# Second layer regrouped, copies spread anew, LayerNorm between the layers by token with 20 unread products, constants of the last LayerNorm loaded over value tiles

## The diff under test

The order of the second layer's 80 units is given unit by unit (STREAM): v0 alternates with q0, the first four k0 units with the first half of z. Seven tables are set anew; the 44 copies lie 16 behind units 4 to 15 (22 before), 8 behind z, 4 behind output units, none at the LayerNorm (4 before) and 16 behind units of the second layer (6 before). The landing slots 4 and 5, the cache tiles and the sample mask lie over tensors that the convolution has finished with, and their first loads are issued before the LayerNorm ends. LayerNorm between the layers takes mean and variance with token columns on partitions, spreads them with a product of ones and a diagonal, and TensorE does 6 and 14 products of 128x512 that nothing reads. The output projection's first four units are in the loop with the last heads, and the gates are split into halves; the last LayerNorm uses bn_stats, and its constants are loaded into the tiles. The core of the diff:

```diff
-STEPS = [("v0", 0), ("v0", 1)] + [(b, h) for b in ("q0", "q1", "q2") for h in (0, 1)]
-for h in (0, 1):
-    STEPS += [("k0", 4 * h + j) for j in range(4)] + [(b, h) for b in ("k1", "k2", "v1", "v2")]
-STEPS += [("z", 0), ("z", 1)]
...
+def alternate(heavy, light):
+    return [x for pair in zip(heavy, light) for x in pair]
...
+def whole(b, half):
+    return [(b, half, u) for u in range(4)]
...
+STREAM = alternate(whole("v0", 0), whole("q0", 0)) + alternate(whole("v0", 1), whole("q0", 1))
+STREAM += [x for b in ("q1", "q2") for half in (0, 1) for x in whole(b, half)]
+STREAM += alternate([("k0", j, 0) for j in range(4)], whole("z", 0))
+STREAM += [x for b in ("k1", "k2", "v1", "v2") for x in whole(b, 0)]
+STREAM += [("k0", j, 0) for j in range(4, KC)]
+STREAM += [x for b in ("k1", "k2", "v1", "v2", "z") for x in whole(b, 1)]
+SLOTS = len(STREAM)
+ends = {x[:2]: r for r, x in enumerate(STREAM)}
+STEPS = sorted(ends, key=lambda s: ends[s])
...
 CENTER1_AT = {2: (0, 1), 3: (2, 3), 4: (4,), 5: (5,), 6: (6,), 7: (7,)}
 SHIFT_AT = 7
+PRE = 5
+TOK3 = (C_CTX, C_CTX + P, NY - P)
...
+COPY_AT = {n: 1 + (n >= 12) for n in range(4, U_Z0)} | {n: 1 for n in range(U_Z0, U_OUT0)} \
     | {n: n % 2 for n in range(U_OUT0, U_L1)}
-LN_COPIES = 4
-COPY1_AT = {0, 2, 53, 57, 61, 67}
...
-YTURN_AT = {9: 0, 10: 1}
-PIECE_AT = {r: t for t, r in enumerate((33, 35, 38, 42, 46, 50, 54))}
-KEYS_AT = {3: 1, 5: 1} | {r + 1: 1 for r in list(PIECE_AT)[:-2]}
...
-NEW_AT = 75
-PICK_AT = 77
+COPY1_AT = {1, 5, 9, 55, 57, 59, 61, 70, 73, 76, 77, 78, 79, 80, 81, 83}
...
+YTURN_AT = {2: 0, 3: 1}
+PIECE_AT = {r: t for t, r in enumerate((33, 35, 38, 42, 45, 49, 53))}
+KEYS_AT = {r + 1: 1 for r in list(PIECE_AT)[:-2]}
...
-HEAD_AT = {r: i for i, r in enumerate((46, 49, 52, 54, 56, 58, 60, 62, 66, 69, 72, 74, 75, 76, 77, 78, 79))}
-OUT_TICK = {5: 0, 9: 1, 13: 2}
+NEW_AT = 77
+PICK_AT = 78
+HEAD_AT = {r: i for i, r in enumerate((50, 53, 56, 58, 60, 62, 64, 66, 70, 73, 76, 77, 78, 79, 80, 81, 82, 83))}
+OUT_TICK = {5: 0, 9: 1, 13: 2, 17: 3}
+GB_AT = 76
+OT_AT = {77: 0, 78: 1, 82: 2}
...
+            u_rep = sb("u_rep", [P, 2, GROUPS, NREP], where=lay0)
+            bands = sb("bands", [P, 2, GROUPS, PACKS, IB], where=lay0)
+            acc = sb("acc", [P, 2, NM + NCTX], where=lay0)
+            sg = sb("sg", [P, 2, NX], where=lay0)
...
             mask_p = sb("mask_p_sb", [P, NS], where=lay1)
...
+            for n in range(U_OUT0, U_OUT0 + KC):
+                load_unit(n + LAND)
+                copy_next(COPY_AT[n])
+            load_tiles(1)
+            load_unit(U_L1 + LAND)
+            load_tiles(1)
+            load_unit(U_L1 + LAND + 1)
+            sp.dma_start(mask_s[:, :], d["mask_s"]).then_inc(masks_in, 16)
+            load_unit(U_L1 + LAND + 2)
+            load_unit(U_L1 + LAND + 3)
+            load_unit(U_L1 + LAND + 4)
+            load_unit(U_L1 + LAND + 5)
...
+                if r == GB_AT:
+                    sp.wait_ge(tile_used, NPIECE)
+                    for i, name in enumerate(("norm_g", "norm_b")):
+                        sp.dma_start(tiles[0:NOS, i, 0:D], d[name].to_broadcast([NOS, D])).then_inc(gb_in, 16)
                 if r in COPY1_AT:
                     copy_next(1)
...
+            def stats1():
+                pe.wait_ge(summed, 2 * (KC - 1) - 1)
+                for t, a in enumerate(TOK3):
+                    pe.matmul(B[4][:, 2 * t:2 * t + 2], row_sum[:, a:a + P], ones_d[:, 0:2], start=t == 0, stop=False)
+                pe.wait_ge(res_done, KC)
+                for t, a in enumerate(TOK3):
+                    mm = pe.matmul(B[4][:, 2 * t:2 * t + 2], res[:, KC - 1, a:a + P], ones_d[:, 0:2], start=False, stop=t == 2)
+                mm.then_inc(mean_sum, 1)
+                pe.wait_ge(sq_used, 2 * (KC - 1) - 1)
+                for t, a in enumerate(TOK3):
+                    pe.matmul(B[5][:, 2 * t:2 * t + 2], sq_sum[:, a:a + P], ones_d[:, 0:2], start=t == 0, stop=False)
+                pe.wait_ge(sq_done, 2 * KC)
+                for t, a in enumerate(TOK3):
+                    mm = pe.matmul(B[5][:, 2 * t:2 * t + 2], sq[:, (KC - 1) % 2, a:a + P], ones_d[:, 0:2], start=False, stop=t == 2)
+                mm.then_inc(sq_total, 1)
+            def spread(x):
+                pe.wait_ge(made, 4)
+                pe.wait_ge(diag_done, x + 1)
+                for t, a in enumerate(TOK3):
+                    mm = pe.matmul(B[6 + x][:, a:a + P], ones[:, :], diag[:, x, t, :], start=True, stop=True)
+                mm.then_inc(spread_done, 1)
+            def fill(count):
+                for _ in range(count):
+                    mm = pe.matmul(B[3][:, :], x_hi[:, 0, 0:P], x_hi[:, 1, 0:512], start=True, stop=True)
+                mm.then_inc(filled, 1)
             wait_lo(pe, 0)
...
-            stats(1)
+            stats1()
+            spread(0)
+            fill(FILL[0])
+            spread(1)
+            fill(FILL[1])
...
+                for par in range(2):
+                    out = B[3][:, 0:KC * NQ].rearrange("p (j c q) -> p j c q", j=4, c=2)[:, :, par, :]
+                    mm = pe.matmul(out, so_own[:, par * P:(par + 1) * P], pick[:, :, :], start=True, stop=True)
                 mm.then_inc(pick_done, 1)
...
+            def project_out(x):
+                n, (u, half) = U_OUT + x, divmod(x, 2)
+                if u % 2 == 0 and half == 0:
+                    pe.wait_ge(mids_lo_done, u // 2 + 1)
+                if half == 0:
+                    pe.wait_ge(mid_lo_done, u + 1)
+                if x < 2:
+                    pe.wait_ge(evac, len(STEPS) - (0 if own_banks["z", 1] == (x,) else 1))
+                wait_lo(pe, n)
+                for c in range(2):
+                    k = 2 * u + c
+                    mm = triple(B[half][0:NOS, :], n, None, mid_hi[:, k, :], mid_lo[:, k, :], k == 0, k == KC - 1,
+                                slice(c * HALF, (c + 1) * HALF), True)
+                mm.then_inc(unit_used, 1)
...
-            turn_outputs(0)
-            turn(STEPS[-1])
-            turn_outputs(1)
-            tick(HEADS + 1)
-            turn_outputs(2)
-            project_out(0)
-            project_out(1)
+                if r in OT_AT:
+                    turn_outputs(OT_AT[r])
+            project_out(4)
             turn_outputs(3)
-            project_out(2)
-            project_out(3)
+            project_out(5)
+            project_out(6)
+            project_out(7)
...
+                dve.tensor_tensor(res[:, k, LIVE], res[:, k, LIVE], by[:, LIVE], ALU.add).then_inc(moved, 1)
...
+            def add_ahead(m):
+                dve.wait_ge(mean_out, 3)
+                dve.scalar_tensor_tensor(out=u_in[:, m, LIVE], in0=u_in[:, m, LIVE], scalar=ALPHA, in1=shift[:, LIVE],
+                                         op0=ALU.mult, op1=ALU.add).then_inc(ahead_done, 1)
+            def make_diag(x, row):
+                dve.tensor_tensor(diag[:, x, :, :], ident[:, :].unsqueeze(1).to_broadcast([P, 3, P]),
+                                  tiny[:, row, :].unsqueeze(2).to_broadcast([P, 3, P]), ALU.mult).then_inc(diag_done, 1)
...
+                if m < PRE:
+                    dve.scalar_tensor_tensor(out=res[:, m, LIVE], in0=u_in[:, m, LIVE], scalar=ALPHA, in1=out0_bank(m)[:, LIVE],
+                                             op0=ALU.mult, op1=ALU.add).then_inc(res_done, 1)
+                else:
+                    dve.wait_ge(ahead_done, m - PRE + 1)
+                    dve.tensor_tensor(res[:, m, LIVE], u_in[:, m, LIVE], out0_bank(m)[:, LIVE], ALU.add).then_inc(res_done, 1)
...
+                if m < KC - 1:
+                    for k in CENTER1_AT.get(m, ()):
+                        center(1, k)
+                    if m + 1 >= PRE:
+                        add_ahead(m + 1)
+                    lo(U_OUT0 + 4 + m)
+            dve.wait_ge(consts_in, 48)
+            dve.wait_ge(mean_sum, 4)
+            dve.tensor_scalar(tiny[:, 0, :], B[4][:, 0:6:2], -1.0, 0.0, ALU.mult, ALU.add).then_inc(tiny_done, 1)
+            dve.wait_ge(tiny_done, 1)
+            dve.tensor_tensor(tiny[:, 1, :], tiny[:, 0, :], tiny[:, 0, :], ALU.mult).then_inc(tiny_done, 1)
+            make_diag(0, 0)
+            dve.wait_ge(tiny_done, 2)
+            dve.wait_ge(sq_total, 2)
+            dve.tensor_tensor(tiny[:, 2, :], B[5][:, 0:6:2], tiny[:, 1, :], ALU.subtract).then_inc(var_done, 1)
+            dve.wait_ge(spread_done, 1)
+            move(1, 0)
+            dve.wait_ge(std_done, 2)
+            dve.reciprocal(tiny[:, 4, :], tiny[:, 3, :]).then_inc(tiny_done, 1)
+            dve.wait_ge(tiny_done, 3)
+            make_diag(1, 4)
+            move(1, 1)
+            dve.wait_ge(spread_done, 2)
             scale(1, 0)
             scale(1, 1)
...
+                if r == PICK_AT:
+                    gate_sample(0)
+                if r in OT_AT:
+                    gate_outputs(OT_AT[r])
+                if HEAD_AT.get(r) == HEADS:
+                    gate_sample(1)
```

(96 more changed lines are left out.)

225 lines of the change are left out of this document (79 added, 146 removed).

## The computation

```python
D_MODEL = 1024; SEQ = 512; DEC_SEQ = 8; HEAD_DIM = 64; N_HEADS = 16
GROUPS = ((128, 1), (512, 4), (2048, 16))          # (window, dilation)

def conv_mixer(x, buf, w_in, dw_w, dw_b, ln_g, ln_b, w_out):
    a, gl, z = jnp.split(jnp.einsum('btd,de->bte', x, w_in), 3, axis=-1)
    u_all = jnp.concatenate([buf, a * jax.nn.sigmoid(gl)], axis=1)
    c = layer_norm(causal_depthwise_conv31(u_all, dw_w) + dw_b, ln_g, ln_b)
    return jnp.einsum('bte,ed->btd', jax.nn.silu(c) * jax.nn.silu(z), w_out), u_all[:, -30:]

def dilated_attn_mixer(x, kv_bufs, p0, w_in, w_out):
    h = jnp.einsum('btd,de->bte', x, w_in)         # [q,k,v of 3 groups | z], 10 x 1024 columns
    # per group: window attention at its stride over cache + new rows; the new caches are outputs
    # the groups are merged by a softmax over their log-sum-exp
    return jnp.einsum('bte,ed->btd', o * jax.nn.silu(z), w_out), new_kv

for i in range(2):                                 # layer 0: conv, layer 1: attention
    y = layer_norm(ALPHA * y + mixer(y), norm_g[i], norm_b[i])
```

## The kernel as it stood

| | before |
|---|---|
| time, median of 3 runs | 514.99 us |
| profiled execution, its own time | 517.3 us |
| its span, slowest core (core 6) | 515.5 us |
| granted clock of core 6, mean share | 0.964 |
| TensorE matmul busy | 467.2 us (91%) |
| VectorE / ScalarE busy | 363.7 us (71%) / 202.6 us (39%) |
| moved by the queues | 121.58 MB, mean 236 GB/s |
| chain that ended last | PE 76%, DMA 9%, DVE 8%, ACT 4% |

### Profiler output for the unedited kernel

The page is one execution under the profiler, slowest core; times in us unless marked ns, Lnnn a source line. Parts: engine busy times, 40 slices in busy tenths (PEclk is TensorE's granted clock), DMA queues, the critical chain, the costliest instruction groups (busy, mean ns, idle before and its releaser), DMA issues.

```text
span 515.5 us, 9045 instructions; the slowest of 8 cores (507.8 to 515.5 us)
## 1 busy us (share of the span) xinstructions
PE 467.2 (91%) x3587; PEld 363.8 (71%) x3587; DVE 363.7 (71%) x699; ACT 202.6 (39%) x270; POOL 2.5 (0%) x11
## 2 busy tenths in 40 slices
PE   1999799989999989939998799999999999999872
PEld 1989589958988989917775469665687756556651
DVE  2589958996896887888437996566646765568734
ACT  4541022202325554447233663326425433334542
POOL 0000000000000000001000000000000000000000
PEclk9999899989999989968999999999999999999977
DMA  8997999999867588562999999599895679994410
GB/s 220 309 300 170 239 257 264 254 228 251 258 224 240 158 255 236 194 189 96 260 290 317 277 331 319 167 334 323 289 287 170 173 235 325 279 341 165 150 30 29
DMA packets 34253, 121.58 MB, mean 236 GB/s; under 512 B 6676, under 2 KB 9364, under 8 KB 31844
## 3 DMA queue, kind: packets, MB, share of 16 engines
q1 hardware_dynamic: 34212, 121.02, 78.9%
HBM read 106.20 MB, written 27.34 MB: 259 GB/s over the span
## 4 chain that ended last, share of the span: by engine, by line
PE 76%; DMA 9%; DVE 8%; ACT 4%; issue 3%; SPq 1%; DVEq 0%; ACTq 0%
PE pair L613 39%; PE pair L621 14%; PE pair L637 6%; DMA landing<-w_units 5%; PE pair L762 4%; DVE w_lo L1166 2%; PE pair L870 2%; PE pair L898 2%; DMA u_rep<-u_in 2%; PE pair L815 1%; DMA u_in<-xu 1%; PE pair L872 1%; PE pair L881 1%; ACT w_hi L998 1%; DVE acc L1217 1%
## 5 line engine op out<-in xcount | busy, mean ns | idle before, releaser
L998 ACT ACTIVATE w_hi<-landing 128x1024 fp32r<-128x1024 f32 x120 | 126.1, 1055 | 114.8 <-PE pair L613 55.8
L1166 DVE TENSOR_TENSOR w_lo<-landing,w_hi 128x1024 fp32r<-128x1024 f32 x120 | 145.0, 1219 | 36.7 <-ACT w_hi L998 36.5
L613 PE MATMUL pair<-w_hi,y_hi 128*128 128x512 f32 (+2 forms) x192 | 82.3, 429 | 13.2 <-DVE y_lo L1166 9.5
L613 PE MATMUL pair<-w_hi,y_lo 128*128 128x512 f32 (+2 forms) x192 | 77.5, 403 | 0.0
L613 PE MATMUL pair<-w_lo,y_hi 128*128 128x512 f32 (+2 forms) x192 | 77.2, 402 | 0.0
L621 PE MATMUL pair<-x_hi,w_hi 128*128 128x260 f32 x256 | 53.2, 289 | 10.9 <-DVE x_lo L1166 10.9
L613 PEld LDWEIGHTS pair<-w_hi,y_hi 128*128 128x128 f32 (+2 forms) x192 | 33.7, 175 | 36.6 <-issue 17.0
L1217 DVE SCALAR_TENSOR_TENSOR acc<-u_in,vec_sb,acc 128x358 f32<-128x358 f32 (+1 forms) x160 | 57.5, 444 | 0.0
L621 PE MATMUL pair<-x_lo,w_hi 128*128 128x260 f32 x256 | 52.1, 285 | 0.0
L621 PE MATMUL pair<-x_hi,w_lo 128*128 128x260 f32 x256 | 52.0, 285 | 0.0
L621 PEld LDWEIGHTS pair<-x_hi,w_hi 128*128 128x128 f32 x256 | 40.1, 191 | 11.9 <-issue 11.7
(11 more groups left out here) (169 smaller groups left out, 610.1 us busy)
## 6 DMA issues: line engine op xcount, KB each, us to landing
landing<-w_units SPq DMA_DIRECT2D x120, 512.0 KB, 6.7
kept<-cache SPq DMA_DIRECT2D x36, 480.0 KB, 10.8
u_rep<-u_in SPq DMA_DIRECT2D x32, 283.0 KB, 10.6
tiles<-k_pieces SPq DMA_DIRECT2D x6, 1024.0 KB, 8.5
tiles<-v_pieces SPq DMA_DIRECT2D x6, 1024.0 KB, 9.1
kept<-cache SPq DMA_DIRECT2D x8, 504.0 KB, 8.6
u_in<-xu SPq DMA_DIRECT2D x4, 580.0 KB, 10.3
res<-xy SPq DMA_DIRECT2D x1, 1536.0 KB, 17.0
```

The lines of the kernel that those rows point to most:

```text
L613: mm = pe.matmul(out, *ops, start=first and q == 0, stop=last and q == 2)
L998: act.activation(w_hi[:, n % RING, :], land(n), ACT.Copy).then_inc(hi_done, 1)
L1166: return dve.tensor_tensor(out, x, hi_.bitcast(F32), ALU.subtract)
```

## Expected

TensorE was taken to wait for other engines or transfers in three places; LayerNorm 5.5, early second layer 5, end 8 and layer 0's copies 1 make 19.5 us from 515: 495.5 us, range 488 to 504.

## On the chip

Faster: a run takes 3.3% less time than it did.

The kernel after takes 498.02 us (median of 4 runs, 497.04 to 499.14), the one before 514.99 (median of 512.95, 514.99 and 517.39; with the slower fourth run of 521.17 it is 516.19). The ratio is 0.9669, with a 95% interval of 0.9609 to 0.9729: faster by 3.3%, or 17.0 us between the medians.

What follows compares the result with a forecast made beforehand.

Steps and rivals of the forecast that it cites:

- the three places: Where TensorE was said to wait for other engines or transfers: LayerNorm between the layers, early second layer, and end.
- the end: Last stretch of the kernel: output products in idle time, clock, gap, wider gathers, shorter last LayerNorm; 8 us gained.
- the first layer: Layer 0: fewer copies there may give 1 us.
- the LayerNorm: Between the layers: three-column mean and variance plus unread products holding the clock; 5.5 us gained in sum.
- the early second layer: Long waits for weights: alternating v0 with q0, early units, keys and mask, and later copies win 5 us.
- filling the idle time with output products: At the end, output products in the idle time ahead of them should give 4 us.
- The wide gathers: At the end, wider gathers in place of small ones should give 1 us.
- The 4 us: Between the layers, 4 us gained of a gap of 11.3, from operations on three columns.
- The clock part: Second layer's start: granted clock of 0.50 loses some 2.5 us; 20 unread products should keep it up.
- The other side: Unread products end late, copies behind slot 55 delay the end's weights, last heads serialize: 507 us, within 2%, chance 0.07.

## Looking back

### Why the forecast came out near, and which of its terms did not

The forecast was a gain of 19.5 us from 515, to 495.5 us; the measured times are 514.99 and 498.02 us, a gain of 17.0. The direction and the three places were right, but the sum was near because its errors cancel: the end and the first layer gave more than forecast, the LayerNorm and the early second layer less. Point by point, with the means of the eight cores in the two traced executions (in which the mean of the cores' spans fell by 20.7 us):

The main cause of the gain is the end of the kernel: from the first product of k0 (a block of the second layer's keys, 32 units into that layer) to the last output product it takes 186.4 us instead of 197.1. The forecast put 8 us on it, the last LayerNorm included; it gave 10.7 and, behind the last product, 1.4 more. The step that failed is what the gain was said to come from. It was said that filling the idle time with output products gives 4 us. With the first four output units put back behind the last head the stretch grew by 0.8 us only, which isn't resolved (187.2; by 2.7 if it is set against 184.5, the stretch with the last six copies left out). With the gates and transposes put behind the last head too it grew by another 4.0 (191.2), and the kernel took 500.03 us. What stood in the idle time before was a chain on the other engines; on core 6 of the kernel before, the table load and the gate of z on ScalarE, the gating on VectorE, and the two roundings:

```profile
485.05 1.28 ACT L1101
486.35 0.51 ACT zT L1101
...
488.11 0.23 DVE qz L1516
...
490.18 0.27 ACT y_hi L1129
490.45 0.02 issue
490.47 0.47 DVE y_lo L1166 x2
```

In the last 40 us before its last product TensorE stood idle 5.0 us on every core of the kernel before. With this chain done before the last heads it is 1.0 us where no weights are late, 1.4 on five cores with the output units behind the last head, and 3.5 on every core with the gates and transposes there too.

The wide gathers were sized at 1 us. With the narrow ones back they alone took 3.2 us more, and the stretch 4.1; on five of the cores the granted clock fell behind them besides.

The first layer was given 1 us, for six copies fewer. It gave 5.0. With the six copies put back among its units it ended 3.1 us later (214.5 against 211.4), and the kernel took 497.55 us, against 493.94 for a kernel that has the same copies but for these six. The rows that the convolution's products wait for stand behind the copies in the one queue: they landed after 5.7 to 6.8 us (medians by core) in the kernel after, and after 8.9 to 10.5 with the six copies back. Where TensorE then stood, the granted clock fell on top: on core 0 of the kernel before 79 products took 6.59 us at 0.57 that after took 4.11 at 1.00. The forecast gave these copies 1 us and no mechanism. The remaining 1.9 us isn't explained by a run, and can be the execution.

LayerNorm between the layers was given 5.5 us: 4 in the gap and 2.5 in the clock, less 1. With the old one put back the way to the first k0 product was 2.0 us longer, and the gap itself 11.0 instead of 10.3 us. The 4 us failed. On core 0 the second diagonal, which carries the reciprocal, is ready 5.0 us after the last product, at 217.50 us; its spread starts at 218.60, since the six unread products ahead of it run partly at half the clock until 218.80; from the spread to the first operands another 3.6 us pass, and the second layer starts 0.6 us after those are there, behind the last fourteen unread products. So even without the unread products' 1.7 us the chain of small steps would take 8.6 us, where the forecast had 7.3 in all. With one unread product in each place the gap was 9.8 us. The clock part was right in kind: 1.00 instead of 0.50 at the start of the second layer.

The early second layer was given 5 us, nearly all the time in which TensorE stood. It gave 1.6 (88.6 less the 87.0 with only the old LayerNorm put back), in which the order, the early loads and the copies moved away from there can't be told apart. On the slowest core it is busy 36.90 us in 258 to 300 us, against 37.31 on the slowest core of before, with the transfer engines busy 0.98 of the time in both; that fits a window still bound by the transfers, but no run tests it, and the alternation alone wasn't tried.

The other side was named rightly in one part: the copies moved behind the second layer's 55th unit would delay the weights of the end. They did. With the last six left out the kernel took 493.94 us instead of 498.02, no core stood for weights, and the last stretch was 184.4 to 184.8 us on every core instead of 184.4 to 190.8. The last weight unit took 20.99 us from issue to landing on the slowest core, core 0. The page "DMA: Bandwidth & Descriptors" of the Trainium skill, section "Queues, rings and completion order", says that each transfer engine takes its work in the order of the queue and that a completion is signalled only after that engine's earlier writes. The trace fits that but doesn't show it: units issued between 455 and 475 us landed after 11.5 to 20.5 us, without the last copies after 5.3 to 11.1, yet on core 0 only two of the six copies had been issued ahead of the last unit and four right behind it. No run tells the ones from the others.

What each part is worth by the runs, in us of the mean core: gates and transposes earlier 4.0, wide gathers 3.2, copies out of the first layer 3.1, new LayerNorm 2.0, order, early loads and fewer copies at the start of the second layer 1.6, output units among the heads 0.8 to 2.7; the last copies take back 1.9. Not tied to a run are 1.9 us in the first layer, the 1.4 behind the last product, and some 4.6 of the end when 0.8 is taken, of which 1.7 lay at the gathers of the new values. That is 7.9 of 20.7 us, and a part of it can belong to the traced executions, since the medians of the times differ by 17.0 only.

### What to carry to other kernels

Where copies that nobody waits for share a queue with loads that somebody does, place them by who waits for a load at that time, and not by the bandwidth that is free: six copies cost 3.1 us in the first layer, and six others 4.1 at the end through the slowest core. At the end of a kernel look for the chain behind the last big input and start it earlier: that was worth 4.0 us here, and other products put into its wait at most 2.7. And read more than one execution before stages are added up: the traced pair gained 20.7 us by the mean core and 18.1 by the slowest, the medians of the times 17.0.

### What the runs showed of the hardware

Narrow products have a price of their own: eight gathers of 8 columns (16 instructions) took 1.86 us and two of 32 columns (4 instructions) 0.42, for the same output. On five of eight cores the granted clock fell below 1.00 during or right behind the narrow ones, to 0.50 in 462 to 468 us on three of them, while TensorE is shown busy 6.00 of 6 us; with the wide ones, in the kernel after, it stayed at 1.00 on all cores from 448 to 470 us. One trace shows this, and it was not taken again. Twenty products that nothing reads kept the granted clock at 1.00 in the first 4 us of the second layer, which was 0.50 there on core 0 with two of them and with none. The stretch that follows gained 1.2 us with that, which isn't resolved, and less than the 2.5 us that 5 us at half the clock suggest; why, no run shows. And a weight unit of 512 KB near the end landed in 5.3 to 11.1 us or in 11.5 to 20.5 (medians by core), without and with the last six copies in the queue.
